# A backbone layer on eight cores: the first two output sets placed inside the last retention head

**Profile.** The page is one execution under the profiler, slowest core; times in us unless marked ns, Lnnn a source line. Parts: engine busy times, 40 slices in busy tenths (PEclk is TensorE's granted clock), DMA queues, the critical chain, the costliest instruction groups (busy, mean ns, idle before and its releaser), DMA issues.

```text
span 1159.2 us, 26358 instructions; the slowest of 8 cores (1147.4 to 1159.2 us)
## 1 busy us (share of the span) xinstructions
PE 976.3 (84%) x9189; PEld 625.3 (54%) x9296; DVE 550.1 (47%) x1481; ACT 575.4 (50%) x838; POOL 386.8 (33%) x552
## 2 busy tenths in 40 slices
PE   1276888998999999999988699999997298999993
...
POOL 2235531505133150513320112222222377323556
PEclk9999999999999999999999899999999598999997
...
DMA packets 58032, 78.24 MB, mean 67 GB/s; under 512 B 5552, under 2 KB 48304, under 8 KB 57648
## 3 DMA queue, kind: packets, MB, share of 16 engines
...
q10 hardware_dynamic: 1872, 0.44, 0.3%
...
## 4 chain that ended last, share of the span: by engine, by line
PE 65%; issue 10%; DVE 9%; DMA 7%; ACT 5%; POOL 4%; DVEq 0%; SPq 0%; ACTq 0%; POOLq 0%
PE PS L1498 14%; PE PS L827 11%; PE PS L768 9%; PE PS L1191 9%; PE PS L806 6%; PE PS L765 5%; DMA s_WG<-wg 3%; DMA s_wm<-w_mod 3%; PE PS L1483 3%; PE PS L1196 2%; ACT s_E L879 2%; DMA s_XT<-xs 2%; DVE s_oa L1020 1%; ACT s_onr L1303 1%; PE PS L837 1%
## 5 line engine op out<-in xcount | busy, mean ns | idle before, releaser
L879 ACT ACTIVATE s_E<-PS 128x1024 bf16<-128x1024 f32 x304 | 308.8, 1024 | 177.6 <-PE PS L806 175.1
L827 PE MATMUL PS<-s_vS,s_E 128*128 128x129 bf16 x2176 | 168.6, 220 | 13.2 <-ACT s_E L879 7.1
L827 PEld LDWEIGHTS PS<-s_vS,s_E 128*128 128x128 bf16 x2176 | 140.9, 98 | 61.0 <-issue 25.9
L768 PE MATMUL PS<-s_hTa,s_WA 128*128 128x512 bf16 x529 | 146.6, 384 | 14.0 <-DVE s_tza L982 5.0
L1100 POOL TENSOR_TENSOR s_ss<-s_ss,s_eps 128x2 f32<-128x2 f32 x48 | 9.5, 198 | 319.7 <-DVE s_o L1024 319.7
L1498 PE MATMUL PS<-s_hTa,s_WG 128*128 128x512 bf16 x375 | 91.2, 395 | 20.5 <-DMA s_WG<-wg 19.7
L806 PE MATMUL PS<-s_qT,s_kT 64*128 64x256 bf16 x1088 | 106.8, 275 | 0.0
L1191 PE MATMUL PS<-s_WR,s_hTa 128*128 128x256 bf16 x768 | 89.9, 273 | 0.0
L768 PEld LDWEIGHTS PS<-s_hTa,s_WA 128*128 128x128 bf16 x576 | 44.9, 98 | 69.3 <-issue 42.1
L1191 PEld LDWEIGHTS PS<-s_WR,s_hTa 128*128 128x128 bf16 x768 | 73.8, 98 | 7.8
L1072 POOL TENSOR_TENSOR s_rs<-s_rs,s_ropeS 128x512 f32<-128x512 f32 x48 | 61.0, 1270 | 49.0 <-DVE s_rs L990 48.8
...
## 6 DMA issues: line engine op xcount, KB each, us to landing
s_WG<-wg POOLq DMA_DIRECT2D x16, 1024.0 KB, 11.3
...
s_WA<-wa POOLq DMA_DIRECT2D x8, 1024.0 KB, 10.1
...
s_wm<-w_mod POOLq DMA_DIRECT2D x4, 1024.0 KB, 29.5
...
```

Of the source, the lines that this page charges most:

```text
L768: ins = pe.matmul(PS[:, b, :], lhsT=W[:, x, c0:c0 + 128], rhs=hcols(t, x, a * 512, 512), start=(x == 0), stop=(x == 7))
L827: ins = pe.matmul(PS[:, 4 + qt, m * 256:m * 256 + 129], lhsT=E[:, m, j, qt * 128:(qt + 1) * 128], rhs=vap, start=(kp == 0 and j == 0 and m ...
L879: act.activation(out=t.E[gs % 3], in_=PS[:, b:b + 2, :].rearrange("p m (j q) -> p m j q", j=2), func=AF.Exp, scale=0.125).then_inc(s.ex, 1)
```

**Starting point.**

- median of three runs: 1160.53 us (1160.53 to 1161.56)
- profiled execution, its own time: 1160.23 us
- its span on the slowest core, core 2: 1159.2 us
- spans of the eight cores: 1147.4 to 1159.2 us
- TensorE busy on core 2: 976.3 us, 84%
- VectorE, ScalarE, GpSimd busy: 550.1, 575.4, 386.8 us
- WG loads, page, median from issue to landing: 11.3 us, sixteen of them

**Computes.**

```
# per retention head: state update, chunk outputs, normalise, gate with silu(z)
orr = layernorm(o_fwd + o_bwd) * ret_gn_g ;  orr = (orr * silu(zr)) @ w_pr
# output stage
g  = sigmoid(h @ w_gate + b_gate) ;  ga, gr = split(g)
m  = ga * (oa @ w_pa) + gr * orr
y  = layernorm(ALPHA * x + gate * (m @ w_out)) * ln_g + ln_b
```

**Modification.** The meeting between retention and output stage is taken out. A last round of its own (`LAST_PE` and its like) replaces the ninth round. In it the eight TensorE units of output sets 0 and 1, written ("G", 8, u) with u = 4 n + q, stand between the last head's oo and ot units; their tanh and products stand in the tables of ScalarE and VectorE as ("G", n, q). The output programs of these three engines begin with set 2. A G unit waits for the reader of the last tenant of its bank (`in_bank`). The ot units no longer take a bank in turn: ot of part a uses the bank of oo of part a. WG of turns 0 and 1 is loaded at the start of GpSimd's rounds 6 and 7, the first four pieces of w_out by SP when T(7,9) is through. GpSimd's and SP's output programs wait for VectorE's last product of retention, ot(7,2), SP's also for the stores of the final states. The tiles ta, tr and the small statistics swap places with WOc, WOl and lnrow.

```diff
     p4 = Arena(nc, BIG + 112 * KB, TOP - 16 * KB)
-    t.WOc = p4.alloc("WOc", [128, 8, D], BF16)
-    t.WOl = p4.alloc("WOl", [128, 8, D], BF16)
-    t.lnrow = p4.alloc("lnrow", [128, 2, D])
...
+    t.WOc = p4.alloc("WOc", [128, 8, D], BF16)
+    t.WOl = p4.alloc("WOl", [128, 8, D], BF16)
+    t.lnrow = p4.alloc("lnrow", [128, 2, D])
...
-    s.end = {(ph, e): sem(f"end{ph}_{e}") for ph in (2, 3) for e in ENGS}
+    s.end = {(ph, e): sem(f"end{ph}_{e}") for ph in (2,) for e in ENGS}
...
+LAST_PE = (("aa", 7, 2), ("oo", 7, 0), ("G", 8, 0), ("G", 8, 1), ("oo", 7, 1), ("oo", 7, 2), ("G", 8, 2), ("ot", 7, 0), ("G", 8, 4),
+           ("G", 8, 3), ("ot", 7, 1), ("G", 8, 6), ("G", 8, 5), ("ot", 7, 2), ("G", 8, 7))
+LAST_DVE = (("c2", 7, 0), ("aa", 7, 2), ("oo", 7, 0), ("oo", 7, 1), ("oo", 7, 2), ("ot", 7, 0), ("G", 0, 0), ("ot", 7, 1),
+            ("G", 0, 1), ("G", 1, 0), ("ot", 7, 2), ("G", 1, 1))
+LAST_ACT = (("sp", 7, 0), ("sf", 7, 0), ("sb", 7, 0), ("G", 0, 0), ("nm", 7, 0), ("G", 0, 1), ("G", 1, 0), ("nm", 7, 1),
+            ("nm", 7, 2), ("G", 1, 1))
+LAST_POOL = (("oo", 7, 0), ("oo", 7, 1), ("oo", 7, 2))
+G_ORDER = [u for kind, h, u in LAST_PE if kind == "G"]
...
-def rounds(table):
-    return [(kind, h - back, a) for h in range(9) for kind, a, back in table if 0 <= h - back < 8]
+def rounds(table, last):
+    return [(kind, h - back, a) for h in range(8) for kind, a, back in table if h >= back] + list(last)
...
-    units = [ev for ev in rounds(ROUND_PE) if ev[0] != "U"]
-    turning = [ev for ev in units if ev[0] != "oo"]
+    units = [ev for ev in rounds(ROUND_PE, LAST_PE) if ev[0] not in ("U", "G")]
+    turning = [ev for ev in units if ev[0] not in ("oo", "ot")]
     p.unit = {ev: i for i, ev in enumerate(units)}
     p.bank = {ev: i % NB3 for i, ev in enumerate(turning)}
-    p.bank.update({ev: OO_BANK[ev[2]] for ev in units if ev[0] == "oo"})
+    p.bank.update({ev: OO_BANK[ev[2]] for ev in units if ev[0] in ("oo", "ot")})
+    p.in_bank = {p.bank[ev]: ev for ev in units}
...
-def wait_bank3(pe, s, ev):
-
-    if ev in PLAN3.before:
-        kind, h, a = PLAN3.before[ev]
-        if kind in ("aa", "ot"):
-            pe.wait_ge(s.b_dve, PLAN3.dve_at[kind, h, a])
-        else:
-            pe.wait_ge(s.b_act, PLAN3.act_at[kind, h, a])
+def wait_read3(pe, s, ev):
+
+    kind, h, a = ev
+    if kind in ("aa", "ot"):
+        pe.wait_ge(s.b_dve, PLAN3.dve_at[kind, h, a])
+    else:
+        pe.wait_ge(s.b_act, PLAN3.act_at[kind, h, a])
...
-    for ev in rounds(ROUND_PE):
+    for ev in rounds(ROUND_PE, LAST_PE):
         kind, h, a = ev
         i = h % 2
+        if kind == "G":
+            out_unit(nc, t, s, a)
+            continue
         if kind != "U":
-            wait_bank3(pe, s, ev)
             b = B3[ev]
+        if ev in PLAN3.before:
+            wait_read3(pe, s, PLAN3.before[ev])
...
-                pe.wait_ge(s.b_act, PLAN3.act_at["nm", h - 1, 2])
+                wait_read3(pe, s, ("ot", h - 1, 2))
...
-    pe.drain()
-    meet(pe, s, 3, "pe")
...
-    for ev in rounds(ROUND_ACT):
+    for ev in rounds(ROUND_ACT, LAST_ACT):
         kind, h, a = ev
         i = h % 2
+        if kind == "G":
+            out_tanh(nc, t, s, h, a)
         if kind in ("T", "z", "qt", "kt"):
...
-    for ev in rounds(ROUND_DVE):
+    for ev in rounds(ROUND_DVE, LAST_DVE):
         kind, h, a = ev
         i = h % 2
+        if kind == "G":
+            out_product(nc, t, s, h, a)
         if kind in ("T", "qt", "aa", "oo", "ot"):
...
-    for kind, h, a in rounds(ROUND_POOL):
+    for kind, h, a in rounds(ROUND_POOL, LAST_POOL):
         i = h % 2
         if kind == "load":
             if 1 <= h < 7:
                 pool.wait_ge(s.r_pe, U3["z", h - 1, 2] + 1)
                 load_wr(nc, d, t, s, h + 1)
+            if h >= 6:
+                load_wg(nc, d, t, s, h - 6)
...
-    load_wg(nc, d, t, s, 0)
-    load_wg(nc, d, t, s, 1)
-    pool.wait_ge(s.rn, 24)
-    pool.wait_ge(s.dup, 24)
-    meet(pool, s, 3, "pool")
...
 def sp_ret(nc, d, t, s):
     sp = nc.sync
     for h in range(8):
+        if h == 7:
+            sp.wait_ge(s.r_pe, U3["T", 7, 9] + 1)
+            for kt in range(4):
+                load_wo(nc, d, t, s, kt)
         sp.wait_ge(s.stc, 10 * h + 2)
         for pb in range(2):
             sp.dma_start(out=d.nst[pb, h], in_=t.fin[h % 2][:, pb, :]).then_inc((s.fin_st0, s.fin_st1)[h % 2], 16)
-    sp.wait_ge(s.fin_st0, 128)
-    sp.wait_ge(s.fin_st1, 128)
-    meet(sp, s, 3, "sp")
...
+def load_wo(nc, d, t, s, kt):
+    v = d.wout.rearrange("(kt p) c -> p kt c", p=128)
+    nc.sync.dma_start(out=t.Z[kt % 4], in_=v[:, kt, :]).then_inc((s.wo_ld0, s.wo_ld1, s.wo_ld2, s.wo_ld3)[kt % 4], 16)
+
+def g_at(u):
+
+    return G_ORDER.index(u) + 1 if u < 8 else u + 1
+
+def out_unit(nc, t, s, u):
+
+    pe = nc.tensor
+    n, q = u // 4, u % 4
+    j, tg = OUT_SETS[n]
+    b = wg_buffer(wg_turn(n))
+    pe.wait_ge((s.wg_ld0, s.wg_ld1, s.wg_ld2)[b], 16 * wg_count(wg_turn(n)))
+    if u >= NB4:
+        m, p = (u - NB4) // 4, (u - NB4) % 4
+        pe.wait_ge((s.g_a, s.g_r, s.g_ta, s.g_tr)[p], m + 1)
+    else:
+        wait_read3(pe, s, PLAN3.in_bank[u])
+    if q == 3 and n in (0, 1, 16):
+        pe.wait_ge(s.b_dve, PLAN3.dve_at["ot", 7, tg])
+    src = t.hTa if q < 2 else t.oagT if q == 2 else t.orgT
+    for kt in range(8):
+        ins = pe.matmul(t.PS[:, u % NB4, :], lhsT=t.WG[b][:, kt, q * 128:(q + 1) * 128], rhs=src[:, kt, tg * 512:(tg + 1) * 512],
+                        start=(kt == 0), stop=(kt == 7))
+    ins.then_inc(s.g_pe, 1)
+
+def out_tanh(nc, t, s, n, q):
+
+    act = nc.scalar
+    j = OUT_SETS[n][0]
+    if n >= 2 and q == 0:
+        act.wait_ge(s.g_m, n - 1)
+    act.wait_ge(s.g_pe, g_at(4 * n + q))
+    act.activation(out=(t.ta, t.tr)[q][n % 2], in_=t.PS[:, (4 * n + q) % NB4, :], func=AF.Tanh, scale=0.5,
+                   bias=t.bgTh[:, 8 * q + j:8 * q + j + 1]).then_inc((s.g_a, s.g_r)[q], 1)
+
+def out_product(nc, t, s, n, q):
+
+    dve = nc.vector
+    g = (t.ta, t.tr)[q][n % 2]
+    dve.wait_ge((s.g_a, s.g_r)[q], n + 1)
+    dve.wait_ge(s.g_pe, g_at(4 * n + 2 + q))
+    dve.scalar_tensor_tensor(out=g, in0=g, scalar=1.0, in1=t.PS[:, (4 * n + 2 + q) % NB4, :],
+                             op0=ALU.add, op1=ALU.mult).then_inc((s.g_ta, s.g_tr)[q], 1)
...
+    for n in range(2, 24):
+            out_unit(nc, t, s, 4 * n + q)
...
-    pool.wait_ge(s.ln_ld, 16)
+    pool.wait_ge(s.b_dve, PLAN3.dve_at["ot", 7, 2])
     for n, (j, tg) in enumerate(OUT_SETS):
         for turn in range(2, 16):
             old = turn - 2 if turn < 8 else turn - 3
             if turn != 8 and set_end(old) == n - 1:
-                pool.wait_ge(s.g_pe, 4 * n)
+                pool.wait_ge(s.g_pe, max(4 * n, 8))
                 load_wg(nc, d, t, s, turn)
...
+        if n == 17:
+            pool.wait_ge(s.ln_ld, 16)
...
 def sp_out(nc, d, t, s):
     sp = nc.sync
+    sp.wait_ge(s.b_dve, PLAN3.dve_at["ot", 7, 2])
+    sp.wait_ge(s.fin_st0, 128)
+    sp.wait_ge(s.fin_st1, 128)
     sp.dma_start(out=t.lnrow, in_=d.lnrow).then_inc(s.ln_ld, 16)
-    wov = d.wout.rearrange("(kt p) c -> p kt c", p=128)
-    for kt in range(8):
-        if kt >= 4:
-            sp.wait_ge(s.wo, 2 * (kt - 3))
-        sp.dma_start(out=t.Z[kt % 4], in_=wov[:, kt, :]).then_inc((s.wo_ld0, s.wo_ld1, s.wo_ld2, s.wo_ld3)[kt % 4], 16)
+    for kt in range(4, 8):
+        sp.wait_ge(s.wo, 2 * (kt - 3))
+        load_wo(nc, d, t, s, kt)
```

More of the change, by code:

```diff
@@ L1138 @@
 KD_AT = {6: 1, 7: 2, 8: 3, 9: 4, 0: 5, 1: 6, 2: 7, 3: 8, 4: 9, 5: 10}
-def rounds(table):
-    return [(kind, h - back, a) for h in range(9) for kind, a, back in table if 0 <= h - back < 8]
+def rounds(table, last):
+    return [(kind, h - back, a) for h in range(8) for kind, a, back in table if h >= back] + list(last)
 def plan_retention():
     p = NS()
-    units = [ev for ev in rounds(ROUND_PE) if ev[0] != "U"]
-    turning = [ev for ev in units if ev[0] != "oo"]
+    units = [ev for ev in rounds(ROUND_PE, LAST_PE) if ev[0] not in ("U", "G")]
+    turning = [ev for ev in units if ev[0] not in ("oo", "ot")]
     p.unit = {ev: i for i, ev in enumerate(units)}
     p.bank = {ev: i % NB3 for i, ev in enumerate(turning)}
-    p.bank.update({ev: OO_BANK[ev[2]] for ev in units if ev[0] == "oo"})
+    p.bank.update({ev: OO_BANK[ev[2]] for ev in units if ev[0] in ("oo", "ot")})
+    p.in_bank = {p.bank[ev]: ev for ev in units}
     p.before = {ev: turning[i - NB3] for i, ev in enumerate(turning) if i >= NB3}
-    act, dve = rounds(ROUND_ACT), rounds(ROUND_DVE)
+    act, dve = rounds(ROUND_ACT, LAST_ACT), rounds(ROUND_DVE, LAST_DVE)
     p.act_at = {ev: sum(e[0] in ("T", "z", "qt", "kt", "nm") for e in act[:i + 1]) for i, ev in enumerate(act)}
@@ L1305, in act_ret @@
             ins.then_inc(s.b_act, 1)
-    act.drain()
-    meet(act, s, 3, "act")
 def dve_ret(nc, d, t, s):
@@ L1375, in dve_ret @@
```

(17 more changed lines are left out.)

20 lines of the change are left out of this document (4 added, 16 removed).

**Estimate beforehand.** Core 2 was taken as TensorE-bound, with 19.7 us of waits for WG. Set 8 at 963.5 (23.8 us gained) plus 171.9 gives 1135.4; core 7 ends at 1137.9, so the median is 1139, range 1133.5 to 1146.

**Effect.** Run time went down by 1.5%.

The change takes the median from 1160.53 to 1143.31 us. The ratio is 0.985, 95% interval 0.984 to 0.987, that is 15 to 19 us faster. The same kernel in a second series on another chip gave 1141.5 against 1159.9 us, ratio 0.984 (0.983 to 0.986). (Three of the experiments, e8_alone, e9_tailscale and e10_x, ran where most executions were longer, those of the kernel before too, 1167 us in the median; of them the ratios are read.) The forecast was 1139, with a range of 1133.5 to 1146.

What follows compares the result with a forecast made beforehand.

Steps and rivals of the forecast that it cites:

- The bound before: Core 2's last 300 us: TensorE work nearly throughout, with two waits for WG, 16.55 + 3.16 = 19.7 us.
- what is late next: Ahead of set 4: turn 2's weights, issued at 921.3 behind GpSimd's scalings and sums; TensorE waits 9.2 us.
- turn 3 is hidden: Ahead of set 6: turn 3's load lands at 948.85, just under set 6's 949.7, with 0.7 us to spare.
- the rest: From set 8 to the end on core 2: 171.9 us, with no weight late.
- rival E: Output loop: five late loads give back what was gained; at 14.7 us each 31 us return, 1170 us; chance 0.03.
- G0 to G7 at the full clock: Last head's tail: TensorE keeps its full clock through the G units; sets 0 and 1 done at 910.1 instead of 939.56.
- rival B: At G0 the clock also falls; everything behind shifts 2.0 us, 1141 us (to 1144 with a longer landing); chance 0.14.
- The landing of turn 2: Ahead of set 4: turn 2's WG load takes 11.6 us, landed at 932.9, first matmul at 933.1.
- The clock behind the wait: After set 4's wait: TensorE restarts at the lower clock, costing 2.8 us, with 0 and 2.8 as ends.
- The slowest core: End of the kernel: core 7, reaching oo(7,0) at 894.45, 2.5 us behind core 2, ends last at 1137.9.
- Rival C: WG loads land in about 6 us; set 4 starts at 927.7, set 8 5.4 us earlier, 1134 us; chance 0.04.
- D: Output loop bound by its loads: turns 3 to 7 at 13 us each return 8.5 us, 1148 us; chance 0.06.

Runs made afterwards that it cites:

- e8_alone: The changed kernel with SP's loads of lnrow and w_out 4 to 7 held until set 4's first unit is done; ratio 0.995 (0.991 to 0.998).
- e9_tailscale: e3_scale with the eight G units behind head 7's oo and ot units instead of between them; ratio 0.984 (0.979 to 0.989).
- e10_x: The changed kernel with later w_out scalings and reordered last-head units, plus SP's three X loads held until all scalings are done; ratio 0.972 (0.967 to 0.976).
- e3_scale: The changed kernel with w_out's scalings at sets 4 to 11 instead of 0 to 7, turn 8 at set 13; 1134.47 us, ratio 0.978.
- e4_order: The changed kernel with the last head's units reordered, G1 and G2 filling the waits around oo(7,0); 1135.22 us, ratio 0.979.

**The prediction against the runs, step by step.**

**Right.** The bound before, and what is late next. The load of turn 2 sits behind VectorE's last ot product and two rounds of GpSimd at 5.9 us each (915.07 to 926.74 is 11.7, forecast 11.9); one wait for WG is left, ahead of set 4; turn 3 is hidden or nearly (0.4 to 0.6 us of wait on cores 1, 2, 6 and 7, none on the others); no load is late from set 8 on; the rest is 171.6 us (forecast 171.9); no table load was added; the early loads of turns 0 and 1 were there. e3_scale shows the scalings as the cause, not only their place in the chain. Two slips of arithmetic changed nothing: a load has 13.8 - 2.3 = 11.5 us until its set, not 11.3, and rival E's own prices decide at 13.3 us a load, not at about 14.

**The step that failed: G0 to G7 at the full clock.** The forecast gave rival B 0.14 and it came on all eight cores. The timeline shows TensorE idle 1.41 us, then oo(7,0) in 0.4 us, then idle 1.34, and then G0 and G1 in 5.30 us instead of 3.62 on seven cores (5.05 on the eighth). The argument against it had been core 1's 2.40 us wait without loss: one gap with dense work on both sides, where here two stand about a group of small matmuls. I had the right rows for B (small matmuls after 890.5 are already slow) and weighed them too low. It moved set 2 from the forecast +18.2 to +19.8 and the load's issue from +29.4 to +31.0. The 1143.3 us measured are thus what rival B gave with a longer landing (1141 to 1144), and not the forecast's own 1136 to 1142; the stated range held both. e4_order fills both gaps and keeps 1.00, and with the gaps filled the loss is gone. The Trainium skill ("TensorE: Matmul & The Clock Gate", section "HAM oscillation — how this bites in real kernels") describes how matmuls that wait for a DMA start again at the lower clock. The wait ahead of set 4 agrees (granted clock 0.53), and at G0 the clock fell as well (0.69), behind waits for ScalarE and VectorE.

**Two terms that were mis-sized.** The landing of turn 2: forecast 11.6 us, 14.05 on core 4; from issue to first matmul 14.3 against the forecast 11.8, 2.5 us more. It is the mean that fits (12.3 over eight cores, 11.2 in the second series), and the slowest core is the one with a long landing: taking one row's value for the core that ends last was the error. The kernel before had this landing at 8.9 to 11.9 us over its cores. Why it came to 10.7 to 14.1 in the change is not known; lnrow had landed by then, and the w_out loads stood there before too. The clock behind the wait: forecast 2.8 us, 2.3 on core 4 and 1.3 to 2.6 on all (1.8 to 3.0 in the second series).

**The slowest core.** Forecast core 7 with oo(7,0) at 894.45; it was core 4 at 895.79. In the kernel before core 4 was there at 890.93; its retention began 5.3 us later in this execution and took 0.4 us less. Which core is last depends on the execution, more than a forecast from one profile can say.

Together, on the slowest core: forecast span 1137.9, measured 1142.6. Of the 4.7 us, 1.3 are the start, 1.6 the clock at G0, 2.5 the landing, −0.5 the clock after it, −0.3 the rest; the sum is 4.6.

**Rival C** (landings in 6 us) is out: turn 2 landed in no profile in less than 8.8 us. "DMA: Bandwidth & Descriptors" of the Trainium skill, section "Measured (HBM→SBUF, 128 partitions, SWDGE, issued from GpSimd)", has 6.15 us for the transfer of 1 MB with one core streaming. Here, with eight cores at it and a source of twice the width, the measurement decides: 9.9 us from issue to landing in the mean of e8_alone. **D and E** did not happen in the change. There the X loads stand beside turn 3, which has 14 to 18 us to land because TensorE waited at set 4, and turns 4 to 7 have no load of SP beside them. In e3_scale that wait is gone and SP's loads stand beside turns that have 11.5 us, and the waits show, at 0.4 to 2.7 us a load and not at the 3.4 of rival E; e10_x shows the part of the X loads in them.

**What the forecast did not ask.** Its sum is nearly right, but it does not say which of the change's parts pays. The early loads alone are 13.0 of 15.5 us at set 8. The interleaving, which the change is about, gives 1 to 1.5 us in it and 10.5 once GpSimd's load is no longer behind the scalings (both at set 8).
